# Hybrid encoder, two layers: the key tile folded into the gates' tile, rows scaled later at the start, two tiles in turn behind the second norm

### Which function is being tuned?

```python
def trunk_layer(x, c, params, past, conv_prefix):
    mod = jax.nn.silu(c) @ w_mod + b_mod
    shift1, scale1, gate1, shift2, scale2, gate2 = split(mod, 6)
    h = rms_norm(x, g1) * (1 + scale1) + shift1
    # h @ w_in -> (a_q, a_k, a_v, a_qi, a_ki, a_w, b_u, b_v, c_q, c_k, c_v, c_f, d_q, d_k, d_v)
    y, rows = token_mixers(h, w_in, ..., w_branch, w_gate, b_gate, w_out, past)
    x = x + gate1 * y
    h = rms_norm(x, g2) * (1 + scale2) + shift2
    f, conv_state = conv_ffn(h, w_up, w_conv, b_conv, w_down, conv_prefix)
    x = x + gate2 * f
    return x, rows + (conv_state,)
# token_mixers: indexer with one key of 32 columns (ki = rope(a_ki)), 8 index heads qi and their
#   weights a_w; top-k attention; chunked gMLP; forgetting attention; stick-breaking attention;
#   merged = sum_i sigmoid(h @ w_gate)_i * (branch_i @ w_branch_i);  return merged @ w_out
# conv_ffn: up = h @ w_up; causal conv of width 3; silu(gate) * value; @ w_down
```

### Which lines change?

- The key's 32 columns and the columns of MISC are loaded as two halves of one piece (key in columns 0 to 63, forget gates at 64, index weights at 96), so the input projection has 25 tiles. The key is turned first, on 32 partitions, and a matmul with a matrix of ones and zeros repeats it on four groups of partitions (`ki_turned`, `ki_spread`). The forget gates are copied to partitions 0 to 7 (`f_moved`).
- In layer 0, too, the first six tiles take rows scaled by the modulation alone. The 16 modulation pieces are taken in two halves: the scales first (before them x and the early constants are loaded), then the shifts, with the first weight piece between them.
- Behind the second norm, two tiles run in turn over the rows as they come; the low rows of the last three blocks come after a pass of low weights.
- One of the last branch tiles moves from the late group to the earlier ones.

```diff
-ROPED = (AQI, AQI + 1, AKI, AQ, AQ + 1, AK, AK + 1)
+ROPED = (AKI, AQI, AQI + 1, AQ, AQ + 1, AK, AK + 1)
-SWAP_AT = {4: (0, 1), 6: (2,), 22: (3,), 24: (4,), 26: (5,), 28: (6,)}
+SWAP_AT = {4: (0, 1, 2), 22: (3,), 24: (4,), 26: (5,), 28: (6,)}
-LATE = KT * (NB - 2) + 4
-TILES = [("in", t) for t in range(NIN)]
+LATE = KT * (NB - 2) + 5
+TILES = [("in", t) for t in range(NIN) if t != AKI]
...
+    if TILES[q] == ("in", MISC):
+        return [(("half", AKI), 0, 0, 0), (("half", MISC), 0, 0, 1)]
...
# SyncE
-            load_first(0, 8)
             sp.dma_start(x[:], x_fm).then_inc(x_loaded, 16)
             sp.dma_start(cst[:, 0:EARLY_CONST], consts[:, 0:EARLY_CONST]).then_inc(start_loaded, 16)
             sp.dma_start(mvec[:], mod_vecs[:, 0:DEPTH * NMV]).then_inc(start_loaded, 16)
-            load_first(8, MOD_A)
+            load_first(MOD_A // 2, MOD_A)
+            load_first(0, 5)
+            sp.dma_start(raw[:, 0, :], stream[0, 0]).then_inc(raw_loaded[0], 16)
+            load_first(5, MOD_A // 2)
...
# GpSimd
                 if l == 0:
-                    pool.wait_ge(hl_ready, upto(l, hl_ready, KT))
-                    q = Q_IN + 2
-                else:
-                    q = lows_and_norm(Q_IN + AHEAD, 1, ((3, 0, 1), (1, 1, 4), (1, 4, KT)))
-                lows(q, Q_UP + AHEAD)
-                q = lows_and_norm(Q_UP + AHEAD, 2, ((2, 0, KT),))
+                    low(slot_for(0, 0), 0)
+                    pool.wait_ge(first_gap, 1)
+                    nc.gpsimd.tensor_tensor(ol[:, :, TP:TP + 2], mod[:, 0:KT, :], oh[:, :, TP:TP + 2].bitcast(F32),
+                                            ALU.subtract).then_inc(first_gap, 1)
+                    lows(1, AHEAD)
+                q = lows_and_norm(Q_IN + AHEAD, 1, ((3, 0, 1), (1, 1, 4), (1, 4, KT)))
+                lows(q, S_UP + AHEAD)
+                q = lows_and_norm(S_UP + AHEAD, 2, ((2, 0, UP_CHUNKS[1][1]), (1, UP_CHUNKS[1][1], KT)))
...
# TensorE
-            for n in range(MOD_A_PAIRS):
-                if n == 5:
-                    pe.wait_ge(start_loaded, 16 * 2)
-                    sum_squares(0, 1)
-                pe.wait_ge(first_loaded[n], 16 * 2)
-                mod_quad(0, n // 2, n % 2, [first[:, 2 * n + i, :] for i in range(2)])
-            mod_turn(0, MOD_A // 4, 1)
+            half = MOD_A_PAIRS // 2
+            for bank, pairs in enumerate((range(half, MOD_A_PAIRS), range(half))):
+                for i, n in enumerate(pairs):
+                    if (bank, i) == (0, 2):
+                        pe.wait_ge(start_loaded, 16 * 2)
+                        sum_squares(0, 1)
+                    pe.wait_ge(first_loaded[n], 16 * 2)
+                    mod_quad(bank, i // 2, i % 2, [first[:, 2 * n + c, :] for c in range(2)])
+                mod_turn(bank, half // 2, bank + 1)
...
+                    if t == AKI:
+                        mm(ps[0:IDX, SWAP_BANK[n], 0:T], cst[0:IDX, perm:perm + IDX], proj[0:IDX, MISC, :], start=True,
+                           stop=True).then_inc(swapped, 1)
+                        return
...
                     if t == 6:
+                        pe.wait_ge(roped, upto(l, roped, 1))
+                        mm(ps[:, 4, 0:T], cst[0:IDX, C_REP:C_REP + P], proj[0:IDX, AKI, :], start=True, stop=True).then_inc(ki_turned, 1)
...
-                    if l == 0 and t == 1:
-                        continue
-                    if l == 0 and t == 0:
-                        pe.wait_ge(lo_ready, upto(l, lo_ready, 2))
-                        for b in range(2):
-                            pe.wait_ge(bank_free[b], taken(l, 0))
-                        for k, high, low in h_terms:
-                            pe.wait_ge(hl_ready, upto(l, hl_ready, k + 1))
-                            for b in range(2):
-                                i = product(ps[:, b, 0:T], b, (1, 0, k == 0, k == KT - 1), [(k, high, low)])
-                                if k == KT - 1:
-                                    i.then_inc(piece_done, 1)
-                        continue
-                    if l and t < NI:
+                    if q < NI:
                         pe.wait_ge(lo_ready, upto(l, lo_ready, q + 1))
+                        pe.wait_ge(bank_free[q % 2], taken(l, q // 2))
+                        o = ps[:, q % 2, 0:CC]
+                        if l == 0 and t == 0:
+                            pe.wait_ge(ul_ready, upto(0, ul_ready, 0))
+                            pe.wait_ge(first_gap, 2)
+                        if l and t == 0:
                             i = first_tile(o, slot_for(l, q), 1)
                         else:
                             i = product(o, slot_for(l, q), (1, 0, True, True), u_terms[1])
...
-                for j in range(4):
-                    up_highs_first(slot_for(l, Q_UP + j), Q_UP + 4 + j, UPB + j, j + 1 if j >= 2 else None, hl_ready if j == 0 else None)
+                early = UP_CHUNKS[1][1]
+                pe.wait_ge(hi_ready, upto(l, hi_ready, S_UP + 6))
+                for j in range(2):
+                    for k in range(early):
+                        passes(j, (k, k + 1), ready=hh_ready)
+                        passes(j, (k, k + 1), rows=ol, ready=hl_ready)
+                for k in range(early, KT):
+                    for j in range(2):
+                        passes(j, (k, k + 1), ready=hh_ready)
+                pe.wait_ge(lo_ready, upto(l, lo_ready, S_UP + 5))
+                passes(0, (0, KT), weights=wlo)
+                passes(0, (early, KT), rows=ol, ready=hl_ready, last=True)
+                passes(1, (early, KT), rows=ol)
+                pe.wait_ge(lo_ready, upto(l, lo_ready, S_UP + 6))
+                passes(1, (0, KT), weights=wlo, last=True)
+                for j in range(2, 4):
+                    pe.wait_ge(hi_ready, upto(l, hi_ready, S_UP + 4 + j + 1))
+                    pe.wait_ge(convolved, upto(l, convolved, j + 1))
+                    for k in range(KT):
+                        passes(j, (k, k + 1))
+                        passes(j, (k, k + 1), rows=ol)
+                    pe.wait_ge(lo_ready, upto(l, lo_ready, S_UP + 4 + j + 1))
+                    passes(j, (0, KT), weights=wlo, last=True)
...
# ScalarE, before layer 0
+            act.wait_ge(scale_known, 1)
+            for k in range(KT):
+                for g, (a, b, o) in enumerate(((0, TP, 0), (TP, T, TP + 2))):
+                    i = A(oh[:, k, o:o + b - a], x[:, k, a:b], ACT.Copy, scale=norm_a[:, 0, k, g:g + 1])
+                i.then_inc(uh_ready, 1)
...
# ScalarE, layer 0
-                    root(1)
-                    for q in range(AHEAD):
+                    high(0)
+                    high(1)
+                    act.wait_ge(mod_ready, upto(0, mod_ready, 0))
+                    A(oh[:, :, TP:TP + 2], mod[:, 0:KT, :], ACT.Copy).then_inc(first_gap, 1)
+                    for q in range(2, AHEAD + 2):
                         high(q)
-                    norm_high(1, 0, KT)
...
# VectorE, before layer 0
-            for k in range(KT):
-                V.tensor_tensor(work[:, k, :], x[:, k, :], rstd[:], ALU.mult).then_inc(x_scaled, 1)
-            mod_take(0, MOD_A_PAIRS)
-            for q in range(2):
-                dve.wait_ge(hi_ready, upto(0, hi_ready, q + 1))
-                V.tensor_tensor(wlo[:, q, :], raw[:, q, :], whi[:, q, :].bitcast(F32), ALU.subtract).then_inc(lo_ready, 1)
-            mod_add(0, 1, 0, MOD_A // 4, 0)
+            mod_take(0, MOD_A_PAIRS // 2)
+            mod_add(0, 1, KT, MOD_A // 8, KT)
             dve.wait_ge(mod_ready, 1)
             norm_scale(first_link, 0, KT, slice(M_G1, M_G1 + KT))
+            dve.sem_inc(scale_known, 1)
+            for k in range(KT):
+                dve.wait_ge(uh_ready, k + 1)
+                for g, (a, b, o) in enumerate(((0, TP, 0), (TP, T, TP + 2))):
+                    i = V.scalar_tensor_tensor(ol[:, k, o:o + b - a], x[:, k, a:b], norm_a[:, 0, k, g:g + 1],
+                                               oh[:, k, o:o + b - a].bitcast(F32), ALU.mult, ALU.subtract)
+                i.then_inc(ul_ready, 1)
+            mod_take(1, MOD_A_PAIRS)
+            mod_add(1, 2, 0, MOD_A // 8, 0)
...
# VectorE, behind the second norm
+                def normed_in_turn(a, b):
+
+                    half = ps[:, 6, 2:2 + T]
+                    for k in range(a, b):
+                        dve.wait_ge(h_scaled, upto(l, h_scaled, KT + k))
+                        V.tensor_tensor(half, x[:, k, :], ps[:, 7, 0:T], ALU.mult).then_inc(x_scaled, 1)
+                        dve.wait_ge(x_scaled, upto(l, x_scaled, KT + k + 1))
+                        affine(2, k, half)
```

More of the change, by code:

```diff
@@ L58 @@
 FROW, WROW = 0, 32
+F_AT, W_AT = 64, 96
 PIECE = 1024
@@ L83 @@
         if _b == NB - 1 and _m >= 4:
-            TILES += [("branch", _g // KT, _g % KT) for _g in range(LATE + 3 * (_m - 4), LATE + 3 * (_m - 3))]
+            TILES += [("branch", _g // KT, _g % KT) for _g in range(LATE - 1 + 3 * (_m - 4), LATE - 1 + 3 * (_m - 3))]
```

(107 more changed lines are left out.)

153 lines of the change are left out of this document (81 added, 72 removed).

### What did one profiled run look like?

How to read it: one execution, slowest core, us unless ns; L and a number is a source line. 1 busy time by engine, 2 the same in 40 slices (tenths; PEclk the granted TensorE clock), 3 DMA queues, 4 the chain that set the end, 5 groups by cost and what they waited for, 6 DMA issues and landing times.

```text
span 1128.1 us, 22987 instructions
## 1 busy us (share of the span) xinstructions
PE 1092.3 (97%) x8300; PEld 998.4 (89%) x8300; DVE 548.5 (49%) x1303; ACT 593.9 (53%) x1095; POOL 692.7 (61%) x310
## 2 busy tenths in 40 slices
PE   4899999999999999999999999999999999999996
PEld 0787888887999999999999788888899999999996
DVE  2546524456267755553246572445535775455212
ACT  1555535545446765555456544554544666555542
POOL 0555434445467877778878544445556778777882
PEclk8899999999999999999999999999999999999999
DMA  9855655856654354445466556574644535444542
GB/s 357 333 174 212 226 205 202 275 180 250 217 188 168 119 185 149 164 170 175 164 209 244 198 221 224 187 259 163 191 128 132 167 132 186 149 168 167 177 164 78
DMA packets 82110, 216.01 MB, mean 191 GB/s; under 512 B 9240, under 2 KB 29280, under 8 KB 81776
## 3 DMA queue, kind: packets, MB, share of 16 engines
q1 hardware_dynamic: 82032, 214.93, 54.8%
HBM read 209.85 MB, written 5.05 MB: 190 GB/s over the span
## 4 chain that ended last, share of the span: by engine, by line
PE 69%; issue 12%; POOL 7%; DVE 4%; DMA 4%; ACT 2%; SPq 2%; POOLq 0%; DVEq 0%; ACTq 0%
PE ps L680 13%; PE ps L682 13%; PE ps L681 13%; PE ps L706 8%; POOL wlo L581 7%; PE ps L707 7%; PE ps L708 7%; DMA raw<-stream 4%; PE ps L636 2%; SPq L477 1%; PE ps L1129 1%; DVE hup L1655 1%; PE ps L630 1%; PE ps L1125 1%; ACT whi L1191 1%
## 5 line engine op out<-in xcount | busy, mean ns | idle before, releaser
L581 POOL TENSOR_TENSOR wlo<-raw,whi 128x1024 fp32r<-128x1024 f32 x282 | 674.5, 2396 | 413.0 <-ACT whi L1191 310.7
L706 PE MATMUL ps<-hh,whi 128*128 128x288 f32 x864 | 263.8, 305 | 1.2 <-ACT gb L1271 0.6
L1191 ACT ACTIVATE whi<-raw 128x1024 fp32r<-128x1024 f32 x204 | 213.6, 1053 | 85.4 <-PE ps L682 66.6
L707 PE MATMUL ps<-hl,whi 128*128 128x288 f32 x864 | 256.2, 297 | 0.0
L708 PE MATMUL ps<-hh,wlo 128*128 128x288 f32 x864 | 255.6, 296 | 0.0
L680 PE MATMUL ps<-oh,whi 128*128 128x290 f32 (+1 forms) x752 | 224.4, 298 | 0.0
L682 PE MATMUL ps<-oh,wlo 128*128 128x290 f32 (+1 forms) x752 | 224.3, 298 | 0.0
L681 PE MATMUL ps<-ol,whi 128*128 128x290 f32 (+1 forms) x752 | 222.8, 296 | 0.0
L706 PEld LDWEIGHTS ps<-hh,whi 128*128 128x128 f32 x864 | 162.8, 188 | 38.8 <-issue 34.7
L707 PEld LDWEIGHTS ps<-hl,whi 128*128 128x128 f32 x864 | 163.1, 189 | 0.1
L708 PEld LDWEIGHTS ps<-hh,wlo 128*128 128x128 f32 x864 | 162.9, 189 | 0.0
(11 more groups left out here) (263 smaller groups left out, 1672.1 us busy)
## 6 DMA issues: line engine op xcount, KB each, us to landing
raw<-stream SPq DMA_DIRECT2D x232, 512.0 KB, 4.4
mraw<-stream SPq DMA_DIRECT2D x40, 1024.0 KB
raw<-stream SPq DMA_DIRECT2D x88, 128.0 KB, 5.0
raw<-stream SPq DMA_DIRECT2D x24, 384.0 KB, 5.3
first<-mod_first SPq DMA_DIRECT2D x16, 512.0 KB, 10.7
raw<-stream SPq DMA_DIRECT2D x24, 256.0 KB, 5.3
o_proj<-proj SPq DMA_DIRECT2D x12, 288.0 KB
kvk<-keys_t SPq DMA_DIRECT2D x6, 512.0 KB, 4.2
```

The source lines that it names most:

```text
L581: nc.gpsimd.tensor_tensor(wlo[:, slot, :], raw[:, slot, :], whi[:, slot, :].bitcast(F32), ALU.subtract).then_inc(lo_ready, 1)
L706: mm(out, whi[:, slot, w], high, start=(i == 0), stop=False)
L707: mm(out, whi[:, slot, w], low, start=False, stop=False)
L1191: A(whi[:, slot, :], raw[:, slot, :], ACT.Copy).then_inc(hi_ready, 1)
```

### What were the times without the change?

| | |
|---|---|
| median of 3 runs (lowest, highest) | 1128.75 us (1128.74, 1131.64) |
| the profiled execution, time and span | 1129.87 us, 1128.1 us |
| mean granted TensorE clock | 0.989 |
| TensorE matmul busy | 1092.3 us (97%), 8300 instructions |
| VectorE, ScalarE, GpSimd busy | 548.5, 593.9, 692.7 us |
| DMA | 216.01 MB, mean 191 GB/s |

### What was predicted before the run?

TensorE was taken to set the time, busy for 1092.3 of 1128.1 us. Gains of 5.3 + 5.6 + 2 = 12.9 us, less 0.9 for new short waits, led to 1116.8 us, range 1113.5 to 1121.0.

### Did it help?

Change in run time: -1.0%.

The changed kernel took 1118.68 us (median of 4 runs, 1117.40 to 1119.14) against 1129.65 us for the kernel before. The ratio is 0.9898, 95% interval 0.9885 to 0.9910: 11 us, 1.0% faster. Beside it again on another occasion it took 1118.74 us against 1129.57, ratio 0.9904 (0.9891 to 0.9918). The profiled executions have spans of 1128.1 and 1115.6 us, 12.5 us apart; single executions of one kernel differ by up to 3.7 us.

A forecast was written before the change was run, and what follows sets the result against it.

The forecast's parts named there:

- the sum: Whole kernel: gains of 5.3 + 5.6 + 2 = 12.9 us, with 0.9 taken off for new short waits.
- the start: Layer 0, from the last modulation products to the first product: a shorter chain gains 2 us; the cold clock stays.
- two tiles in turn: Behind the second norm: less waiting for late rows gains 5.6 us, 4 in layer 0 and 1.6 in layer 1.
- the tile: Both layers: the key's tile goes, one fp32 matmul comes in; net 2.65 us a layer, 5.3 us.
- The term of layer 0: Behind the second norm: first tile 6.6 us instead of 3.2, next about 1.5 us more at half clock; 4 us gained.
- The way to the other side: Removed tile hid the mixers' chains, six tiles in layer 0 stall on banks, clock falls: about 1131 us; slower 0.02.

### Why was the prediction right about the sum and wrong about the start?

**The outcome and its cause.** The change made the kernel 11 us faster (ratio 0.9898, interval 0.9885 to 0.9910), 1118.68 us against a forecast of 1116.8 in a range of 1113.5 to 1121.0. Two of its three parts did it: one tile less in each layer, 7.3 us when changed alone, and two tiles in turn behind the second norm, 5.2 us as the difference of two kernels that differ only in that. (The key turned first and the branch tile that moved to the earlier ones went with the first part and were not measured by themselves.) The third part, the new start of layer 0, gave nothing that the times show: with the old start the kernel took 1118.00 and 1117.77 us. The two parts come to 12.5 us; the start measured 0.7 and 1.0 us slower than the old one (1.6 and 1.0 us if each is set against the kernel before as measured beside it). The intervals overlap and single executions scatter by up to 3.7 us, so that no gain is shown, and a loss isn't either. That the forecast came within 1.9 us was in part luck: the tile gave 2.0 us more than its term, and the start the whole 2 us less.

**The tile was put at 3.2 us less 0.56 for one more fp32 matmul, 5.3 us for both layers.** The mechanism was right, and so was the size of the matmuls. TensorE has next to no idle time here, so the tile's 24 matmuls came off the end. With the tile alone changed TensorE was 2.6 us ahead at the ninth group of modulation products in layer 0 (148.64 against 151.27 us; the forecast had 2.65 a layer). What the sum lacked is short waits of TensorE in the mixers. In layer 0 their absence brought the gain to 3.85 us by the second norm: the kernel before had waited 0.44 us for the copy of the value rows and 0.43 us for a bank that ScalarE was emptying of gate rows, and this execution had neither wait. But such waits scatter: they came to 0.1 to 1.2 us in the other executions with 25 tiles, one for modulation weights among them. In layer 1 the tile and the copy together gave 3.4 us, of which 2.7 is the tile and 0.7 the copy: TensorE had waited 1.0 us for it before, and waited 0.3 us with the tile alone changed and 0 to 0.4 us in the six other profiles with 25 tiles. The copy stands on ScalarE behind a weight piece that landed late before; why that piece lands sooner was not isolated.

**The two tiles in turn were put at 5.6 us, 4 in layer 0 and 1.6 in layer 1.** They gave 3.3 and 1.8 us in the traces: the two tiles take 7.1 us in both layers now, where they took 10.4 and 8.9. The term of layer 0 was too large because it counted most of the half clock twice: once in the 6.6 us of the first tile, and again as 1.5 us in the second. In the kernel before the second tile had full clock again after 1.4 us and took 3.83 us (384.20 to 388.03), 0.6 us over a tile at full clock. The third tile's first record in the timeline of the kernel before:

```profile
388.03 0.30 PE L1125 MATMUL ps<-oh,whi 128*128 128x290 f32 x1
```

Over both tiles the cost is 1.8 us of waits for the last three low rows in each layer, and 1.5 us more where the clock then fell to 1.2 GHz. The fall is not a property of the layer. With the same waits it came in layer 0 alone (before), in both layers (tile alone changed), and in neither (the whole change with the old order put back, 1122.06 us). In the ten places with two tiles in turn, whose one wait is 0.36 us, it never came. So a part of this gain, 1.5 us a layer, is paid out only in executions where the clock would have fallen. It fits that the old order put back cost only 2.5 to 3.4 us, while the two tiles in turn gave 5.2 us where the old order's profile had the fall in both layers. The Trainium skill, "TensorE: Matmul & The Clock Gate", section "What's actually happening", says that "the default state is throttled, and activity releases the throttle", and that the number of matmuls before the release at a kernel's start differs between runs of one kernel. These traces show such a difference for a fall inside the kernel, with granted clocks of 0.84 and 1.00 over the same waits in layer 0.

**The start was put at 2 us. This is the step that failed: nothing of it is left in the times.** It missed twice. First, the first product came at 35.15 us instead of the 33.6 that the sum implies (35.63 less 2): TensorE had been idle for 2.8 us while the inserted weight piece loaded, and ran the last modulation products and their turn at half clock, 1.93 and 1.87 us where each had taken 1.06. (In another execution the turn ran at full clock and the first product came at 34.16.) Second, an earlier first product does not bring the later tiles forward as much. With first products at 35.15 and 34.16 us in two executions of the changed kernel, and at 33.27 with the first weight piece loaded behind the modulation, the third tile began at 43.27, 43.28 and 43.62 us. The limit is the bank of tile 0: ScalarE empties that only after it has rounded the fifth weight piece, and that piece landed at 41.2 to 41.7 us in all three, issued at 35.83, 34.83 and 33.73, while DMA moved 330 to 410 GB/s (means of 5 us). In the first of the three TensorE, in part at half clock, came to the third tile about when the bank was free; in the other two it came too early and waited 0.9 and 2.1 us. The forecast looked for the chain up to the first product and not for the load that the next tiles hang on.

A lead was left all the same, and it did not last. In three executions with the new start (one of them with the old order behind the second norm) the ninth group of modulation products began at 147.58, 147.70 and 148.29 us; in three with the old start and 25 tiles (one of them the tile alone) at 148.46, 148.40 and 148.64. The first tile with normed rows behind the second norm then began at 373.69, 374.43 and 375.27 us against 375.07, 373.89 and 373.78, so that as a group they were no longer ahead. What differs between these points is short waits of TensorE from 250 to 262 us. For the copy of the value rows it waited 0.2, 0.3 and 0.8 us with the new start and not at all with the old one; for modulation weights 0.6 us in one execution with the new start and 0.5 us in one with the old; for the bank with gate rows 0.4 us in each with the new start and 0 to 0.4 us with the old. In the pair where both waits fell on the new start (0.3 and 0.6 us) its lead of 0.7 us was gone by 265 us; in the pair where the old start waited 0.5 us the lead grew to 1.4 us. So the lead is of the size of waits that come and go between executions, and a part of what takes it back, the wait for the copy, came in layer 0 in all executions with the new start and in none with the old one and 25 tiles. What makes the weight piece ahead of that copy land later there stays open.

**The way to the other side** was that the removed tile had hidden the mixers' chains and that the six tiles scaled afterwards would stall on their banks, for 1131 us. The first half did not happen. The second did, in small: the bank of tile 0 cost 0.9 and 2.1 us of waiting in two of the three executions with the new start just named. After the wait of 2.1 us, with the first weight piece loaded behind the modulation, the clock fell too: the third tile took 4.8 us instead of 3.2, and the fourth began 1.9 us later than in the changed kernel (48.41 against 46.49 us), although the first product had come 1.9 us earlier. The median of that kernel, 1117.63 us, is within the scatter of the others.

### What carries over to other kernels?

Where TensorE is busy for 97% of the span, a removed tile is worth its matmuls at their rate, and the first thing to look for beyond that is a late load whose wait it also moves. An earlier first product is worth nothing until the next tiles are shown to come earlier: follow the loads and the bank each of them needs, in the order in which the engine that frees it works. Price a wait that ends in a fall of the clock twice, once without it and once with it, since the same wait had both outcomes here, and count the half clock only once where it spans two tiles.

### What did the runs show of the hardware that was not expected?

- The same three waits, of 1.04, 0.35 and 0.22 to 0.24 us in front of matmuls, left the granted clock at full in some executions and were followed by half clock in others; the fall cost 1.5 us on two tiles of 48 matmuls.
- After the sync queue had waited some 12 us on TensorE in layer 0, one of its next issues took 1.1 to 2.0 us instead of 0.3 to 0.6. With 26 tiles (1.09 us) or the new start (1.42 to 2.00 us) it was the issue of a 512 KB load of cached values; with the old start and 25 tiles that issue took 0.43 us, and a weight load just behind it took 1.26 to 1.57 us. From the issue of the keys to the rounding of the next weight piece it was 8.2 to 8.8 us in the former and 6.8 to 7.1 us in the latter.
